# Mixer gates of a two-layer trunk: seven-product units for the gate matmuls, with the branch products between them

### Which function is being tuned?

```python
proj = u @ w_in                        # 1024 -> 1792 + 3 * 1024
p, q, k, v, bg, cg, xc, gl = jnp.split(proj, idx, axis=-1)
...
gates = jax.nn.sigmoid(gl.reshape(bsz, n, N_BRANCH, D_MODEL) + b_gate.reshape(N_BRANCH, D_MODEL))
merged = (gates[:, :, 0] * (y_pool @ w_branch[:a0])        # 256 rows
          + gates[:, :, 1] * (y_att @ w_branch[a0:a1])     # 512 rows
          + gates[:, :, 2] * (y_conv @ w_branch[a1:]))     # 256 rows
return merged @ w_out, ...
```

### What was edited?

Two of the eight output tiles of a mixer's gates stay plain. The gates of the other six are made by nine units (`GATE_U`), each two output tiles of one branch, in seven products of 4 k-steps. The branch products of unit u run in unit u+1, between its products P7 and P4. Their weights are no longer loaded with the others: they are loaded straight into the space of `w_lo` (slot 0, slot 1 for the last unit), once product P2 of unit u+1 is done with it, and split there in place. The loops are unrolled. Merged tiles are kept in fp32 and rounded only when the gates are over; the first output product takes their first six k-steps ahead of the last two. Four waits are moved besides: the sum and the spread of squares at the start of a block and in the second output half (`at == 9` to 14), the order of the first loads and splits, and twelve matmuls of the down product are set before P4 of the last feed-forward unit (`down_begin`).

```diff
+PLAIN_M = 2
+GATE_U = 3 * (KD - PLAIN_M) // 2
+PLAIN_PAIRS = MIX_PROJ + 2 * PLAIN_M
+MIX_PAIRS = PLAIN_PAIRS + KD // 2
+MIX_GROUPS = 4 * MIX_PROJ + 12 * PLAIN_M + 2 * KD
+BRANCH_K = ((0, 2), (2, 6), (6, 8))
+BRANCH_BANKS = (4, 6, 7)
+QUARTERS = (("C11", 0, 0), ("C21", 0, 1), ("C12", 1, 0), ("C22", 1, 1))
+MG_ORDER = [(k, 0) for k in range(6)] + [(k, 1) for k in range(6)] + [(6, 0), (7, 0), (6, 1), (7, 1)]
...
+        def gate_at(u, quarter):
+            return {"C11": sq[u % 2], "C22": diag[u % 2], "C21": acc_x[0], "C12": acc_x[1]}[quarter][:, :]
+        def gate_tile(u, second):
+            return PLAIN_M + 2 * (u // 3) + second
...
+                def gate_unit(u):
+                    for s in range(2):
+                        slot = 2 * ((PLAIN_PAIRS + u) % 2) + s
+                        free = (w_split, w0 + 2 * (PLAIN_PAIRS + u) + s - 3) if u < 2 else (gu_lo, low_gate("B22", l, u - 2))
+                        load(slot, columns(w_in, l, 0, KD, COL_GATE + D * (u % 3) + P * gate_tile(u, s), slot), free)
+                def branch(u):
+                    (a, z), slot = BRANCH_K[u % 3], branch_slot(u)
+                    sp.wait_ge(gu_prod, prod_gate("P5", l, u) if slot else prod_gate("P2", l, u + 1))
+                    sp.wait_ge(br_hi_made, GATE_U * l + u)
+                    for s in range(2):
+                        src = w_branch[ds(l, 1)].rearrange("a r c -> (a r) c")[:, ds(gate_tile(u, s) * P, P)]
+                        dst = branch_cols(u, s * (z - a), (s + 1) * (z - a)).rearrange("p (k c) -> p k c", c=P)
+                        if u % 3 == 1:
+                            for e in range(2):
+                                rows_ = src[PW + NG * HD * e:PW + NG * HD * (e + 1)]
+                                sp.dma_start(dst[HD * e:HD * e + HD], rows_.rearrange("(k p) c -> p k c", p=HD)).then_inc(br_in, 16)
+                        else:
+                            r0 = (u % 3 // 2) * (PW + NH * HD)
+                            sp.dma_start(dst, src[r0:r0 + 2 * P].rearrange("(k p) c -> p k c", p=P)).then_inc(br_in, 16)
...
+                for u in range(2):
+                    gate_unit(u)
...
+                for u in range(GATE_U):
+                    if u + 2 < GATE_U:
+                        gate_unit(u + 2)
+                    else:
+                        out_pair(u + 2 - GATE_U, [(gu_lo, low_gate("B22", l, u))] * 2)
+                    if u:
+                        branch(u - 1)
+                branch(GATE_U - 1)
...
+            def down_begin(n, l):
+                pe.wait_ge(w_split, split0(l, n) + PLAIN_T + 1)
+                pe.wait_ge(c21_out, per_ffn(l, n, UNITS) + UNITS + 1)
+                for k in range(BEGUN):
+                    pe.wait_ge(mid_lo0, per_ffn(l, n, NF) + k + 1)
+                    wh, wl = (w_tile(part, CHUNK_SLOT[0], k) for part in range(2))
+                    pe.matmul(bank(0), wh, mid_op(0, k, 0), start=k == 0, stop=False, skip_group_check=True)
+                    pe.matmul(bank(0), wh, mid_op(1, k, 0), start=False, stop=False, skip_group_check=True)
+                    pe.matmul(bank(0), wl, mid_op(0, k, 0), start=False, stop=False, skip_group_check=True)
...
-                        if at == 9:
+                        if at == 14:
...
+                def product(what, u, lhs, b, begin, ready=None):
+                    slot, k0 = {"P1": (0, 0), "P2": (0, QK), "P6": (1, 0), "P5": (1, QK), "P7": (2, 0), "P4": (2, QK),
+                                "P3": (3, 0)}[what]
+                    for k in range(QK):
+                        if ready:
+                            ready(k)
+                        wh, wl = (w_tile(part, slot, k0 + k) for part in range(2))
+                        pe.matmul(bank(b), wh, lhs(0, k), start=begin and k == 0, stop=False, skip_group_check=True)
+                        pe.matmul(bank(b), wh, lhs(1, k), start=False, stop=False, skip_group_check=True)
+                        mm = pe.matmul(bank(b), wl, lhs(0, k), start=False, stop=k == QK - 1, skip_group_check=True)
+                    mm.then_inc(gu_prod, 1)
+                def branch(u):
+                    (a, z), slot = BRANCH_K[u % 3], branch_slot(u)
+                    pe.wait_ge(br_split, GATE_U * l + u + 1)
+                    for j, (_, s, hf) in enumerate(QUARTERS):
+                        r = 4 * u + j
+                        if r >= 3:
+                            pe.wait_ge(br_out, 4 * GATE_U * l + r - 2)
+                        b = BRANCH_BANKS[r % 3]
+                        for k in range(a, z):
+                            wh, wl = (w_tile(part, slot, s * (z - a) + k - a) for part in range(2))
+                            pe.matmul(bank(b), wh, br_op(0, k, hf), start=k == a, stop=False)
+                            pe.matmul(bank(b), wh, br_op(1, k, hf), start=False, stop=False)
+                            mm = pe.matmul(bank(b), wl, br_op(0, k, hf), start=False, stop=k == z - 1)
+                        mm.then_inc(br_done, 1)
+                def made(which):
+                    def wait(k):
+                        pe.wait_ge(gs_lo, 3 * (QK * l + k) + (1, 2, 3)[which])
+                    return wait
+                def s3_made(k):
+                    pe.wait_ge(gs3_lo, QK * l + k + 1)
+                for u in range(GATE_U):
+                    at, a, d = GATE_U * l + u, BANK_A[u % 2], BANK_D[u % 2]
+                    first = u == 0
+                    pe.wait_ge(gu_w0_lo, at + 1)
+                    if u >= 2:
+                        pe.wait_ge(gu_c21_out, at - 1)
+                    else:
+                        pe.wait_ge(evac, g_end + (4 if u else 1))
+                    product("P1", u, lambda part, k: x_op(part, k, 0), a, True)
+                    if not first:
+                        pe.wait_ge(gu_c11_out, at)
+                    product("P2", u, lambda part, k: x_op(part, QK + k, 0), BANK_E, True)
+                    pe.wait_ge(gu_lo, low_gate("T2", l, u))
+                    pe.wait_ge(gu_snap1, at + 1)
+                    product("P6", u, lambda part, k: s_op(1, part, k), a, False, made(1) if first else None)
+                    pe.wait_ge(gu_lo, low_gate("T1", l, u))
+                    if u >= 2:
+                        pe.wait_ge(gu_c12_out, at - 1)
+                    else:
+                        pe.wait_ge(evac, g_end + 4)
+                    product("P5", u, lambda part, k: s_op(0, part, k), d, True, made(0) if first else None)
+                    pe.wait_ge(gu_lo, low_gate("T3", l, u))
+                    pe.wait_ge(gu_snap2, at + 1)
+                    product("P7", u, lambda part, k: x_op(part, k, 1), a, False, s3_made if first else None)
+                    if not first:
+                        branch(u - 1)
+                    pe.wait_ge(gu_lo, low_gate("T4", l, u))
+                    pe.wait_ge(gu_snap3, at + 1)
+                    product("P4", u, lambda part, k: x_op(part, QK + k, 1), a, False)
+                    pe.wait_ge(gu_lo, low_gate("B22", l, u))
+                    pe.wait_ge(gu_c22_out, at + 1)
+                    product("P3", u, lambda part, k: s_op(2, part, k), d, False, made(2) if first else None)
+                branch(GATE_U - 1)
...
+                def branch_high(u):
+                    a, z = BRANCH_K[u % 3]
+                    act.wait_ge(br_in, branch_in(l, u))
+                    copy(w_cols(0, branch_slot(u), 0, 2 * (z - a)), branch_cols(u, 0, 2 * (z - a))).then_inc(br_hi_made, 1)
...
+                for u in range(GATE_U):
+                    at, a = GATE_U * l + u, BANK_A[u % 2]
+                    final = u == GATE_U - 1
+                    snap(u, "P1", s1[u % 2][:, :], a, (gu_c11_out, at - 1) if u >= 2 else None, gu_snap1)
+                    if u:
+                        branch_high(u - 1)
+                        sigmoid(u - 1, "C12", gu_scaled, scaled_no(u - 1, 3))
+                    sigmoid(u, "C11", gu_scaled, scaled_no(u, 1))
+                    snap(u, "P6", u2[u % 2][:, :], a, (gu_c12_out, at - 1) if u >= 2 else None, gu_snap2)
+                    if final:
+                        merged_high(range(0, 6))
+                    else:
+                        t_high("T1", u + 1, "P5")
+                    snap(u, "P7", u3[:, :], a, (gu_c22_out, at) if u else None, gu_snap3)
+                    if final:
+                        merged_high(range(6, 10))
+                    else:
+                        t_high("T3", u + 1, "P7")
+                    sigmoid(u, "C22", gu_scaled, scaled_no(u, 2))
+                    if final:
+                        act.wait_ge(br_done, 4 * at)
+                        pair_high(PLAIN_PAIRS, 0, None)
+                        branch_high(u)
+                        products("P4", u)
+                        merged_high(range(10, 12))
+                    else:
+                        w0_high(u + 1)
+                        t_high("T2", u + 1, "P6")
```

(181 more changed lines are left out.)

266 lines of the change are left out of this document (205 added, 61 removed).

### Where does the old version spend its time?

One profiled execution on the slowest core, in us unless ns is written; L12 is line 12 of the kernel. 1 busy time (PEld: TensorE's weight loads), 2 busy tenths in 40 slices (PEclk: granted clock), 3 DMA queues, 4 the chain that ended last, 5 costly groups with the idle time before them and its releaser, 6 DMA issues.

```text
span 2666.8 us, 52838 instructions
## 1 busy us (share of the span) xinstructions
PE 2638.4 (99%) x17936; PEld 2598.4 (97%) x17936; DVE 1708.7 (64%) x2592; ACT 1072.8 (40%) x1938; POOL 903.3 (34%) x730
## 2 busy tenths in 40 slices
PE   8999999999999999999999999999999999999998
PEld 7999999989999999999999999998999999999998
DVE  6888823675444788882389886166554458988612
ACT  5444613333333544461354444143333344444412
POOL 4655302140001566530256651143100035665112
PEclk9999999999999999999999999999999999999999
DMA  4232233212222222223222232232222221223221
GB/s 117 77 87 82 80 91 86 85 49 76 71 76 73 65 77 86 83 79 91 85 68 86 79 91 84 72 102 60 64 72 70 81 80 57 86 79 90 85 73 62
DMA packets 431021, 210.44 MB, mean 79 GB/s; under 512 B 44776, under 2 KB 429258, under 8 KB 430858
## 3 DMA queue, kind: packets, MB, share of 16 engines
q1 hardware_dynamic: 427252, 205.17, 26.8%
q10 hardware_dynamic: 3638, 3.51, 0.4%
HBM read 205.12 MB, written 5.29 MB: 79 GB/s over the span
## 4 chain that ended last, share of the span: by engine, by line
PE 94%; DVE 3%; issue 1%; ACT 1%; POOL 1%; DVEq 0%; ACTq 0%; POOLq 0%
PE ps L752 11%; PE ps L754 11%; PE ps L753 11%; PE ps L660 9%; PE ps L662 9%; PE ps L661 9%; PE ps L844 8%; PE ps L845 7%; PE ps L846 7%; PE ps L688 6%; PE ps L740 4%; DVE mid_lo L2004 1%; PE ps L993 1%; POOL acc_x L2379 1%; PE ps L971 1%
## 5 line engine op out<-in xcount | busy, mean ns | idle before, releaser
L2428 POOL TENSOR_TENSOR w_lo<-raw,w_hi 128x512 fp32r<-128x512 f32 x288 | 426.1, 1489 | 360.1 <-ACT w_hi L1176 358.3
L752 PE MATMUL ps<-x_r,w_hi 128*128 128x320 f32 x1728 | 534.7, 309 | 2.7 <-ACT u L1176 2.7
L754 PE MATMUL ps<-x_r,w_lo 128*128 128x320 f32 x1728 | 534.1, 309 | 0.0
L1743 DVE TENSOR_TENSOR w_lo<-raw,w_hi 128x1024 fp32r<-128x1024 f32 (+1 forms) x236 | 290.4, 1235 | 343.1 <-ACT w_hi L1184 342.9
L2379 POOL TENSOR_TENSOR acc_y<-acc_y,sq 128x320 f32<-128x320 f32 x95 | 95.2, 1002 | 1085.9 <-ACT sq L1194 1082.5
L753 PE MATMUL ps<-x_r,w_hi 128*128 128x320 f32 x1440 | 445.1, 309 | 0.0
L844 PE MATMUL ps<-mid_hi,w_hi 128*128 128x320 f32 x1408 | 438.6, 312 | 1.4 <-DVE mid_lo L2004 1.4
L845 PE MATMUL ps<-mid_lo,w_hi 128*128 128x320 f32 x1408 | 435.2, 309 | 0.0
L846 PE MATMUL ps<-mid_hi,w_lo 128*128 128x320 f32 x1408 | 435.1, 309 | 0.0
L1184 ACT ACTIVATE w_hi<-raw 128x1024 fp32r<-128x1024 f32 (+1 forms) x244 | 248.9, 1026 | 462.2 <-PE ps L846 293.9
L660 PE MATMUL ps<-x_r,w_hi 128*128 128x320 f32 x1088 | 345.4, 317 | 0.0
(11 more groups left out here) (229 smaller groups left out, 5082.7 us busy)
## 6 DMA issues: line engine op xcount, KB each, us to landing
raw<-in_ffn_w_gate_dram SPq DMA_DIRECT2D x352, 128.0 KB, 2.3
raw<-in_ffn_w_up_dram SPq DMA_DIRECT2D x352, 128.0 KB, 2.3
raw<-in_ffn_w_down_dram SPq DMA_DIRECT2D x348, 128.0 KB, 2.2
raw<-in_w_in_dram SPq DMA_DIRECT2D x304, 128.0 KB, 2.3
raw<-in_w_branch_dram SPq DMA_DIRECT2D x64, 128.0 KB, 2.6
raw<-in_w_out_dram SPq DMA_DIRECT2D x64, 128.0 KB, 2.3
raw<-in_ffn_w_down_dram SPq DMA_DIRECT2D x68, 64.0 KB, 1.9
rows<-in_x_prompt_dram SPq DMA_DIRECT2D x4, 512.0 KB, 5.8
```

The costliest lines, as they stand in the source:

```text
L752: pe.matmul(bank(b), wh, lhs(0, k), start=begin and k == 0, stop=False, skip_group_check=True)
L754: mm = pe.matmul(bank(b), wl, lhs(0, k), start=False, stop=k == QK - 1, skip_group_check=True)
L1743: dve.tensor_tensor(w_cols(1, hi_slot, 0, nk), raw_cols(raw_slot, 0, nk), f32(w_cols(0, hi_slot, 0, nk)), ALU.subtract).then_inc(w_split, 1)
L2428: pool.tensor_tensor(w_cols(1, slot, k0, k0 + QK), src, f32(w_cols(0, slot, k0, k0 + QK)), ALU.subtract).then_inc(ws_lo, 1)
```

### What were the times without the change?

| | |
|---|---|
| time, median of 3 | 2668.03 us (2666.29 to 2670.12) |
| profiled execution | 2668.6 us, span 2666.8 us |
| PE busy | 2638.4 us (99%), 17936 matmuls |
| DVE / ACT / POOL busy | 1708.7 (64%) / 1072.8 (40%) / 903.3 us (34%) |
| granted TensorE clock, mean | 0.995 |
| DMA issue of w_branch tiles | x64, 128.0 KB each, 2.6 us from issue to landing |
| DMA issue of w_in tiles | x304, 128.0 KB each, 2.3 us from issue to landing |

### What happened to the run time?

Change in run time: +5.7%.

The changed kernel takes 2819.4 us (median; 2819.17 to 2820.14) against 2668.1 us before: ratio 1.0566, 95% interval 1.0549 to 1.0583. It is 151 us slower, although TensorE executes 216 matmuls fewer. The forecast was slower, at 2750 us within 2690 to 2790: the direction holds, the time lies above the range.

What follows compares the result with a forecast made beforehand. The prediction took the kernel to be bound by TensorE. It summed 2668 - 31.5 (fewer matmuls) - 5 (moved waits) + 120 (stalls) = 2751 us, and predicted 2750 us, range 2690 to 2790.

Steps and rivals of the forecast that it cites:

- The stall: In the gate units, P7 waits for the late-loaded branch weights: 7.5 us in eight units of two layers, +120 us.
- moved waits: The four moved waits were to give perhaps -5 us of the 28 us in which TensorE is idle.
- Matmuls saved: In the gates, 84 matmuls instead of 96 per unit, nine units in two layers, drop 216 matmuls: -31.5 us.
- The other side: SyncE's queue runs far enough ahead that branch weights are there when ScalarE needs them: 2633 us; faster by over 0.2%: 0.15.

### Why was the prediction right in direction and too low?

**The main cause.** The branch weights of a seven-product unit are loaded into space that is free only after product P2 of the next unit, and their DMAs stand in one queue behind eight gate loads that wait for GpSimd's last remainder. In 16 of 18 units ScalarE waits for them ahead of its copy of product P6, which releases P7, and TensorE stops 7.3 us on average. With these loads left out and all other work kept, the kernel took 2667.7 us instead of 2819.4: 151.7 us hang on the load. Swapping the order in the queue alone gave 2726.4 us, that and the copy of P6 ahead of the wait 2689.5 us.

**What failed.** The stall was priced rightly; what was put at nothing is what surrounds it. The forecast let every matmul run at the pace of full clock, and the slow matmuls after the stalls cost 33.6 us. It had no term for preparing the units, and that cost 44.9 us (33.4 idle, 11.5 busy). Against these 78.5 us the moved waits gave 7.7 us more than forecast and the stalls took 3.4 us less, so the time lies 69 us above the 2750 forecast.

**Matmuls saved.** Forecast -31.5 us for 216 matmuls. The count is exact (17936 to 17720), and the pace 0.147 us (changed kernel, 54 steps from start to start between 736.28 and 744.20 us, at full clock) makes 31.7 us. Right as a term.

**The stall.** Forecast +120 us, 7.5 us in 16 units, by a chain: the last remainder, eight gate issues, branch issues and landing, rounding, two sigmoids, copy. Measured 116.6 us, 7.3 us each. In one two-DMA unit of the changed kernel P7 starts 13.3 us after P1 (739.80 to 753.06 us): 4.4 us to the last remainder, 4.1 us for the gate issues, 2.7 us from the first branch issue to the rounding, and 2.0 us for rounding, sigmoids and copy. The forecast had 2.4 us and 2 to 4 more for the merging ahead of it, then 4.0, 3.3 and 2.1 us. Right, and by the mechanism given; 7.5 us was taken from the low end of the 7 to 10 us to which its terms add up.

**The clock: left out.** TensorE, after it had stood still for 6.1 us (747.0 to 753.1 us), came back at the lower level (changed kernel, windows of 2 us; the number before the last two is the granted clock):

```profile
752.00:754.00 2.00, 0.94 (x3) 0.97 (x4) 1.62 (x3) 1.54 (x4) 0.24 (x1) 0.50 0.02 4
754.00:756.00 2.00, 2.00 (x9) 2.00 (x9) 0.00 (x0) 0.00 (x0) 1.03 (x1) 0.50 0.03 8
756.00:758.00 2.00, 2.00 (x11) 2.00 (x10) 0.86 (x2) 0.96 (x2) 0.33 (x1) 0.59 0.00 0
758.00:760.00 2.00, 2.00 (x15) 2.00 (x15) 1.71 (x5) 0.56 (x1) 1.28 (x1) 1.00 0.00 0
```

0.50 is 1.2 GHz of 2.4 GHz; from one matmul's start to the next it is 0.27 us there (754.00 to 756.13 us, 8 steps) instead of 0.147. Around each of the eight long stalls of the first layer, stretches of 8 to 12 us have a granted clock of 0.53 to 0.66. The Trainium skill, "TensorE: Matmul & The Clock Gate", section "HAM oscillation — how this bites in real kernels", describes a kernel that waits for DMA in every step and starts each one at the lower clock; the trace agrees, with 0.50 behind the stall above. The same number of matmuls was busy 2644.7 us here and 2611.1 us without the branch load: 33.6 us. So a stall costs more than its own length: here 116.6 us of waiting brought 33.6 us of slow running, 0.29 us for each us. That is no constant: with the branch loads first in the queue 40.5 us of these waits went with 16.6 us of additional busy time (2627.7 us), 0.41 for each.

**Preparing the units: also left out.** Between the kernel with the moved waits alone, gates plain, and the one without the branch load, idle time rose by 33.4 us (21.6 to 55.0) and busy time fell by only 20.2 instead of 31.7 us. 17.7 us of the idle are waits for the split weights of the two plain steps, where ScalarE and VectorE now make block sums between the splits; 6.2 us are waits for the first unit's weights, and before 3.2 us at its start the profile names nothing. Moving the sums behind the splits, in the kernel with the branch loads first and the copy of P6 ahead of the wait, brought the waits of the plain steps from 17.8 to 7.1 us, with 2.8 us more before the first unit. Of the 11.5 us by which the busy time fell short of the saving, a part is the clock (0.999 with the moved waits alone, 0.996 without the branch load); the rest is not resolved. That is why even a free branch load gives 2667.7 us, 13 us more than the moved waits alone: the matmuls saved are spent on starting the units.

**Moved waits.** Forecast -5 us; alone they gave 12.7 us (2654.7 us, ratio 0.9952, 0.9938 to 0.9965). Too small by 8 us. Of TensorE's waits for sums, squares and copies in the kernel before (5.8, 4.3, 2.7 and 1.8 us, 14.6 in all) 1.1 us is left, but others grew, and its idle time fell by only 6.8 us, near the forecast. The remaining 7.1 us are busy time that the same 17936 matmuls no longer needed, at a mean granted clock of 0.999 instead of 0.995. The step that failed in this term is again the one from a wait to its time.

**The sum again**, from medians where there are runs and from the spans' parts otherwise: 2667.4 - 12.7 (moved waits) - 31.7 (matmuls) + 33.4 (starting the units, idle) + 11.5 (the same, busy time) + 116.6 (waits of P7) + 33.6 (clock after them) = 2818.1 us, against 2819.4 measured. The 11.5 us are what was left over between two runs, so the sum checks the bookkeeping and not each cause.

**The other side.** The forecast named a queue that runs ahead far enough, at 2633 us. Nothing of it was seen: even with the branch loads first in the queue ScalarE stood idle for 3.9 us until they had landed (730.9 to 734.8 us).

What stays open: nine waits for the branch (16.9 us) remain with the branch loads first and the copy of P6 ahead of the wait, and it was not tried to load the weights into space of their own, ahead of the unit; nor was it settled by time whether moving the block sums gains the 7 us by which the medians differ.

### What carries over to other kernels?

When weights are loaded into space that the running step still uses, write down the whole way from "space free" to "first matmul": what stands ahead in the same DMA queue and what that waits for, issue, landing, split, and every operation ahead of the release in the releasing engine's program. If it is longer than the work left for TensorE, it is paid in every step, and no other engine's busy share will show it (VectorE was busy 7 to 9 us of 20 here). Put loads with the nearest deadline first in their queue (93 us here), and price a repeated TensorE stall above its length, since matmuls after it may run at half clock (33.6 us on top of 116.6 us here). Price the fixed work of starting a new scheme as well: here it ate the 31.7 us that the dropped matmuls saved.

### What did the runs show of the hardware?

A stall of 6.1 us was followed by half clock, and a short one was not always. In the kernel with the branch loads first in the queue, TensorE waited 1.2 us for P7 (735.6 to 736.8 us), and every 2 us window around it was granted full clock:

```profile
734.00:736.00 2.00, 1.56 (x11) 1.29 (x9) 0.54 (x1) 1.20 (x3) 0.00 (x0) 1.00 0.87 250
736.00:738.00 2.00, 1.20 (x8) 1.23 (x9) 1.36 (x3) 1.29 (x3) 0.50 (x1) 1.00 0.89 249
738.00:740.00 2.00, 2.00 (x16) 2.00 (x15) 0.66 (x2) 0.96 (x2) 0.92 (x2) 1.00 0.32 82
```

But with the copy of P6 moved as well, a wait of 2.0 us for the branch's split weights ended at 765.9 us, and the next 3 us were granted 0.50:

```profile
766.00:769.00 3.00, 3.00 (x11) 3.00 (x12) 2.38 (x4) 1.52 (x4) 1.79 (x2) 0.50 0.37 106
```

So these runs give no length of a wait below which the clock is safe.

An issue's end in SyncE's queue is not the arrival: two branch issues of 0.92 us from 748.33 were usable by ScalarE at 751.06, 2.73 us after the first issue. The Trainium skill, "Perfetto Trace Analysis", section "DMA Instruction — HWDGE (DVE, Sync)", says that the profiled time of such an instruction leaves out the time in which the DMA engines move the data; the trace agrees with 1.81 us between the end of the issues (749.25 us) and the start of the rounding.
